# A decoder block with gated linear attention: the matmuls of one attention level issued bank by bank in two visits, in place of all four banks in turn in one

## The chip, the cores and the metric

The kernel runs on one core of a Trainium2 chip. Its time is device time in microseconds of that core for one launch of the whole block. The core has five engines with queues of their own: TensorE (PE: its matmuls; PEld: its loads of weights), VectorE (DVE), ScalarE (ACT), GpSimd (POOL) and SyncE (SP), which here issues the DMAs. They meet at semaphores only.

## The reference

One layer on 1024 tokens of width 1024, float32. The part that the change touches is the chunked gated linear attention, 4 heads with keys of 64 and values of 128 channels:

```python
a = rmsnorm(h, ln_mix[i]);  z = a @ w_in[i]
q, k, v, g_out, g_lr, u = jnp.split(z, splits, axis=-1)
gk = jax.nn.log_sigmoid(g_lr @ w_gate_lr[i] + b_gate[i]) / GLA_GATE_NORM
...
diff = bi[:, :, :, None, :] - bi[:, :, None, :, :]       # bi: running sum of gk in the chunk
decay = jnp.exp(jnp.where(mask, diff, -jnp.inf))
attn = jnp.einsum('bhid,bhjd,bhijd->bhij', qi, ki, decay)
o = jnp.einsum('bhij,bhjv->bhiv', attn, vi) + jnp.einsum('bhid,bhdv->bhiv', qi * jnp.exp(bi), S)
```

Around it: a causal multi-scale pooling of other channels of z, an output projection, a SwiGLU feed-forward of width 2816, a sigmoid-gated embedding projection, and norms ahead of each and at the end.

## The kernel before, in words

Tokens are kept along the free axis, channels on the 128 partitions. Every large product is taken in three matmuls (`split3`, lines 1067 to 1069): high part by high part, low by high and high by low. A **unit** (`unit`) is one output tile of 128 channels by 512 tokens: 8 x 3 matmuls of 512 columns, in one of the four banks of the `proj` ring (pb0 to pb3). `v_unit` makes the values with tokens on the partitions, in 48 matmuls of 256 columns.

The input projection runs over 9 blocks of weights b, each in four units j; a place in the program is (b, j). Weights come by DMA, ScalarE makes their high part (`block_hi`), GpSimd the low part (`block_lo`, line 369), and TensorE waits for `w_lo_ready` ahead of each block.

Between units TensorE does small matmuls, called **fills**, each into one bank of the second ring, `aux` (pb4 to pb7). The table `FILLS_AFTER` names the place behind which each fill is issued; `FILL` numbers them in that order. `aux.claim(f)` waits until the bank's last content was drained, and VectorE drains the fills in the same order (`drains_after`), behind the copy of the same place's unit.

The decayed products q·k inside a chunk of 128 tokens are made by levels: **LEVELS** 64, 32, 16, 8, 4, 2 (and 1, done apart as "near"). For level `lev` VectorE writes differences of the decay into one of two halves of `scaled` (`level_diff`), ScalarE exponentiates (`exp_diff`), VectorE multiplies by k and q (`level_scale`, at j = 0 or 2), TensorE multiplies, and VectorE copies the wanted squares into `attn` by a mask (line 869). A level has four fills, n = 0 to 3, one bank each: n % 2 chooses the head of a pair, which sits on the upper or the lower 64 partitions (r), and n // 2 the half of the chunks (c). Each fill is 8 matmuls of 64 rows by 128 weight columns with 64 moving columns, float32, and the trace has two records (passes) for each float32 matmul: 64 passes a level.

Before, `level_fills` (lines 1174 to 1189) issues a level's 32 matmuls at one place, (3, 3) for the first level and then every second unit, the last at (6, 1). The innermost loop is over r, so that neighbouring matmuls use different halves of the partitions. Ahead of them stand one wait for `scaled_ready` and one claim for all four banks.

Of the kernel before, what the change touches and what calls it, by code (L numbers as in the profile page):

```python
# [36 lines left out]
NC = T // TC  # L37
C = 128
NCH = T // C
HEADS, DK, DV = 4, 64, 128  # L40
KEY, VAL = HEADS * DK, HEADS * DV
KP = KEY // P
# [8 lines left out]
LEVELS = (64, 32, 16, 8, 4, 2, 1)  # L51
NEAR = len(LEVELS) - 1
# [21 lines left out]
FILLS_AFTER[3, 1] = [("diag", 0)]  # L74
for _lev in range(NEAR):
    for _half in range(2):
        _at = (3 + (_lev + 1) // 2, 2 * ((_lev + 1) % 2) + 1)
        FILLS_AFTER[_at] = FILLS_AFTER.get(_at, []) + [(_lev, 2 * _half), (_lev, 2 * _half + 1)]
FILLS_AFTER[6, 2] = [("near", 0)]
for _j in range(4):  # L80
# [7 lines left out]
FILL = {}  # L88
# [23 lines left out]
def hybrid_block(nc, x_t, p_t, gains_in, w_in, w_gate_lr, b_gate, w_pool, w_out, w_ffn_gate, w_ffn_up,  # L112
                 w_ffn_down, w_ple_gate, w_ple_proj, consts, out):
    ctx = ExitStack()
    with ctx:
# [4 lines left out]
        def at(name, shape, offset, dt=F32):  # L120
            return nc.alloc_sbuf_tensor_at(name, shape, dt, offset=offset)
# [31 lines left out]
        scaled = at("scaled", [P, 2, KP * T], H0)  # L153
# [41 lines left out]
        def sem(name):  # L195
            return ctx.enter_context(nc.semaphore(name))
# [15 lines left out]
        def u_in(b):  # L212
# [10 lines left out]
        proj, aux = Ring("proj", 0), Ring("aux", 4)  # L223
# [13 lines left out]
        diff_ready, exp_ready, scaled_ready, exp_b_ready, q_ready = (  # L237
            sem("diff_ready"), sem("exp_ready"), sem("scaled_ready"), sem("exp_b_ready"), sem("q_ready"))
# [17 lines left out]
        def in_tile(b, j):  # L256
            return (j % 2, j // 2) if b == NB - 1 else (j // 2, j % 2)

        def out_tile(n):
            return (n % 2, n // 2) if n < 4 else (n // NC, n % NC)  # L260
# [8 lines left out]
        def ple_tile(n):  # L269
            return (n // NC, n % NC) if n < 12 else (6 + n % 2, (n - 12) // 2)  # L270

        def both(c):
            return slice(c * TC, (c + 1) * TC)
# [3 lines left out]
        def slot_of(b):  # L277
            return b % 2, b // 2
# [5 lines left out]
        def ple_slot(b):  # L284
            s = (S_GATE, S_UP)[b % 2]
            return s, FFN_USE[s] + GROUPS + b // 2
# [776 lines left out]
        def _(pe):  # L1063
            M = nc.tensor.matmul
# [40 lines left out]
            def fill(kind, n):  # L1105
                f = FILL[kind, n]
                r, c = n % 2, n // 2
                rows = slice(r * DK, (r + 1) * DK)
                if kind == "o" and n == 0:
                    pe.wait_ge(kv_step, 9)  # L1110
                    pe.wait_ge(aux.drained, f)
                elif kind == "o":
                    pass
                elif kind == "gate" and n == 0:
                    pe.wait_ge(proj.drained, 4)
                    pe.wait_ge(gate_w_landed, 16 * 3)
                elif kind == "dec" and n == 0:
                    pe.wait_ge(log_ready, 1)
                elif kind == "diag":
                    pe.wait_ge(qk_ready, 1)  # L1120
                elif kind == "near":
                    pe.wait_ge(near_ready, 1)
                elif kind == "kt" and n == 0:
                    pe.wait_ge(scaled_ready, 2 * len(LEVELS) + 1)
                elif kind == "kv" and n == 0:
                    pe.wait_ge(aux.drained, FILL["kt", 3] + 1)
                elif kind == "y":
                    pe.wait_ge(pooled_ready, 2 * (n // NC) + 2)
                    pe.wait_ge(mixer_landed, 16 * 3)
                elif kind == "ot":  # L1130
                    pe.wait_ge(o_scaled, 4 if n < 4 else 8)
                aux.claim(f)
                bank = aux.bank(f)
                if kind == "gate":
                    for j in range(2):
                        t = 2 * n + j
                        i = M(bank[:, j * KEY:(j + 1) * KEY], lr[:, t * C:(t + 1) * C], w_gl[:], start=True, stop=True)
                elif kind == "dec":
                    for j in range(4):
                        i = M(bank[:, j * C:(j + 1) * C], soft[:, 4 * (n % 2) + j, (n // 2) * P:(n // 2 + 1) * P], tri[:],  # L1140
                              start=True, stop=True)
                elif kind in ("diag", "near"):
                    sc = scaled[:, 1 if kind == "diag" else NEAR % 2, :].rearrange("p (a t c) -> p t a c", a=KP, c=C)
                    for j in range(NCH * KP):
                        i = M(bank[:, 2 * j:2 * j + 2], sc[:, j // KP, j % KP, :], head_ones[:], start=True, stop=True)  # L1145
                elif kind == "kt":
                    for j in range(4):
                        t, a = 2 * n + j // 2, j % 2
                        i = nc.tensor.transpose(bank[:, j * P:(j + 1) * P], z[:, Z_K + a, t * C:(t + 1) * C], ident[:])
                elif kind == "kv":  # L1150
                    for t in range(2 * n, min(2 * n + 2, NCH - 1)):
                        for a in range(KP):
                            for half in range(2):
                                col = ((t % 2) * KP + a) * DV
                                i = M(bank[half * DK:(half + 1) * DK, col:col + DV],
                                      k_tok[:, t, a * P + half * DK:a * P + (half + 1) * DK],
                                      v_tok[:, t, (2 * a + half) * DV:(2 * a + half + 1) * DV], start=True, stop=True)
                elif kind == "y":
                    g, c = n // NC, n % NC
                    i = M(bank[:], w_pl[:, g, :], z[:, Z_U + g, both(c)], start=True, stop=True)  # L1160
                elif kind == "o":
                    for q in range(4):
                        t, a = 2 * c + q // 2, q % 2
                        o = bank[:, q * DV:(q + 1) * DV]
                        if t:
                            M(o, z[rows, Z_Q + a, t * C:(t + 1) * C], state[rows, t, a, :], start=True, stop=False)  # L1166
                        i = M(o, attn[:, r, t, a, :], v_tok[:, t, (2 * a + r) * DV:(2 * a + r + 1) * DV],  # L1167
                              start=t == 0, stop=True)
                elif kind == "ot":
                    c, hd = n // HEADS, n % HEADS  # L1170
                    for j in range(4):
                        i = nc.tensor.transpose(bank[:, j * P:(j + 1) * P], o_tok[:, hd % 2, 4 * c + j, hd // 2, :], ident[:])
                i.then_inc(aux.filled, 1)

            def level_fills(lev):
                s, f = LEVELS[lev], FILL[lev, 0]
                pe.wait_ge(scaled_ready, 2 * (lev + 1))
                aux.claim(f + 3)
                sc = scaled[:, lev % 2, :].rearrange("p (a t c) -> p a t c", a=KP, c=C)
                for j in range(4 * KP):  # L1180
                    for c in range(NC):
                        t, a = 4 * c + j // KP, j % KP
                        for r in range(2):
                            rows = slice(r * DK, (r + 1) * DK)
                            right = sc[rows, a, t, :].rearrange("p (n s) -> p n s", s=2 * s)[:, :, s:2 * s]
                            i = M(aux.bank(f + 2 * c + r)[:, j * C // 2:(j + 1) * C // 2], sc[rows, a, t, :], right,  # L1186
                                  start=True, stop=True)
                            if j == 4 * KP - 1:
                                i.then_inc(aux.filled, 1)

            def fills_after(b, j):
                for kind, n in FILLS_AFTER.get((b, j), []):
                    if kind not in range(NEAR):
                        fill(kind, n)
                    elif n == 0:
                        level_fills(kind)


            pe.wait_ge(w_lo_ready[0], 1)
# [1 line left out]
            for c in range(NC):  # L1201
# [7 lines left out]
                for m in range(2):  # L1209
# [4 lines left out]
                    if c != m:  # L1214
                        spread_rms(F_NORM1, 0, c)
            fills_after(1, 3)
            for b in range(2, NB):
                s, n = slot_of(b)
                pe.wait_ge(w_lo_ready[s], n + 1)
                for j in range(4):  # L1220
# [4 lines left out]
                    else:  # L1225
                        m, c = in_tile(b, j)
# [7 lines left out]
            for b in range(4):  # L1234
                s, n = slot_of(NB + b)
                pe.wait_ge(w_lo_ready[s], n + 1)
                for j in range(4):
                    u = U_OUT + 4 * b + j
                    proj.claim(u)
                    m, c = out_tile(4 * b + j)  # L1240
# [43 lines left out]
            for pair in range(8):  # L1284
                b, ns = pair // 2, (2 * pair, 2 * pair + 1)
                s, use = ple_slot(b)
                pe.wait_ge(w_lo_ready[s], use + 1)
                for n in ns:
                    m, c = ple_tile(n)
# [16 lines left out]
                for n in ns:  # L1306
                    m, c = ple_tile(n)
# [65 lines left out]
```

## Time and profile before

| | us |
|---|---|
| median of 3 runs | 1242.96 (1242.33 to 1243.22) |
| profiled execution, its own time | 1243.22 |
| its span, first to last instruction | 1241.4 |
| mean granted TensorE clock, share of full speed | 0.988 |
| TensorE busy | 1207.3 (97%) |
| VectorE busy | 543.8 (44%) |
| ScalarE busy | 319.5 (26%) |
| GpSimd busy | 312.3 (25%) |

The 1.8 us between the execution's own time and its span lie before the first and behind the last instruction. PE's busy time holds pipelined matmuls that overlap, so what a piece costs is read from the starts, not from the busy time. The granted clock is 1.00 for 2.4 GHz and 0.50 for 1.2 GHz.

### The profile page before, as it was taken

Reading aid. Unit: us, or ns where it says so; the run is one execution under the profiler, and the core shown is the slowest. Engines: PE = TensorE matmul, PEld = TensorE weight load, DVE = VectorE, ACT = ScalarE, POOL = GpSimd, SP = SyncE. Lnnn points to the kernel's source line nnn. Section 1 sums busy time; section 2 is a strip of 40 time slices with the busy share of each in tenths; the row PEclk is TensorE's granted clock in tenths of the full one; section 3 lists DMA queues with packets and bytes.
Section 4 is the critical chain, followed back from the end, with each engine's and each line's share of the span. In section 5 each row is a group of like instructions: output and inputs, shape, how many; then the busy total and the mean of one; then the engine's idle time right before and its main releaser. Section 6 shows DMA issues by size and latency. Waiting matters only on the chain.

```text
span 1241.4 us, 14329 instructions
## 1 busy us (share of the span) xinstructions
PE 1207.3 (97%) x5856; PEld 1000.8 (81%) x5856; DVE 543.8 (44%) x727; ACT 319.5 (26%) x419; POOL 312.3 (25%) x114
## 2 busy tenths in 40 slices
PE   6999999999999999999999999999999999999994
PEld 5788999777888888888888888888888888877883
DVE  6456576527453333424242424242323333394445
ACT  7321112144333211212121211211112121274332
POOL 2111265223122030404040312121212213183103
PEclk9999999999999999999999999999999999999997
DMA  6210110005103020202010101010110202001003
GB/s 225 85 34 34 35 35 35 34 2 199 38 35 140 30 102 1 101 0 74 27 68 34 68 34 68 34 68 34 35 66 8 93 0 76 0 14 71 9 1 136
DMA packets 15126, 67.77 MB, mean 55 GB/s; under 512 B 1889, under 2 KB 2802, under 8 KB 8818
## 3 DMA queue, kind: packets, MB, share of 16 engines
q1 hardware_dynamic: 15090, 67.26, 15.1%
q8 instruction: 26, 0.43, 0.1%
q14 instruction: 10, 0.08, 0.0%
HBM read 63.06 MB, written 4.19 MB: 54 GB/s over the span
## 4 chain that ended last, share of the span: by engine, by line
PE 91%; DVE 6%; ACT 1%; DMA 1%; issue 1%; POOL 0%; SPq 0%; DVEq 0%
PE pb L1067 28%; PE pb L1068 28%; PE pb L1069 28%; PE pb L1186 1%; DVE e_lo L687 1%; PE pb L1167 1%; PE pb L1166 1%; DVE h L996 1%; PE pb L1103 1%; DMA w_raw<-in_w_in_dram 1%; DVE sums L697 1%; PE pb L1160 1%; PE pb L1145 1%; DVE sums L669 0%; PE pb L1096 0%
## 5 line engine op out<-in xcount | busy, mean ns | idle before, releaser
L369 POOL TENSOR_TENSOR w_lo<-w_raw,w_hi 128x2048 fp32r<-128x2048 f32 (+2 forms) x53 | 232.8, 4400 | 841.2 <-ACT w_hi L457 841.2
L1067 PE MATMUL pb<-f_hi,w_hi 128*128 128x512 f32 x704 | 274.5, 390 | 0.0
L1069 PE MATMUL pb<-f_hi,w_lo 128*128 128x512 f32 x704 | 273.9, 389 | 0.0
L1068 PE MATMUL pb<-f_lo,w_hi 128*128 128x512 f32 x704 | 273.9, 389 | 0.0
L996 DVE TENSOR_TENSOR h<-h,pb 128x512 f32<-128x512 f32 x176 | 119.7, 685 | 87.7 <-PE pb L1069 87.5
L1068 PEld LDWEIGHTS pb<-f_lo,w_hi 128*128 128x128 f32 x704 | 132.1, 188 | 27.6 <-issue 0.2
L1067 PEld LDWEIGHTS pb<-f_hi,w_hi 128*128 128x128 f32 x704 | 132.1, 188 | 27.6 <-issue 0.2
L1069 PEld LDWEIGHTS pb<-f_hi,w_lo 128*128 128x128 f32 x704 | 132.1, 188 | 27.5
L1067 PE MATMUL pb<-gu_hi,w_hi 128*128 128x512 f32 x352 | 137.0, 389 | 0.0
L1069 PE MATMUL pb<-gu_hi,w_lo 128*128 128x512 f32 x352 | 136.9, 389 | 0.0
L1068 PE MATMUL pb<-gu_lo,w_hi 128*128 128x512 f32 x352 | 136.9, 389 | 0.0
L457 ACT CAST w_hi<-w_raw 128x2048 fp32r<-128x2048 f32 (+2 forms) x53 | 93.7, 1789 | 160.2 <-PE pb L1069 160.0
L981 DVE TENSOR_TENSOR gate_t<-pb,rms_all 128x512 f32<-128x512 f32 x44 | 30.3, 691 | 175.8 <-PE pb L1069 175.5
L1067 PE MATMUL pb<-a_hi,w_hi 128*128 128x512 f32 x208 | 86.6, 417 | 11.0 <-POOL w_lo L369 10.6
L981 DVE TENSOR_TENSOR up_t<-pb,rms_all 128x512 f32<-128x512 f32 x44 | 30.4, 691 | 152.8 <-PE pb L1069 152.8
L600 ACT CAST gu_hi<-up_t 128x512 fp32r<-128x512 f32 x44 | 27.3, 622 | 220.6 <-DVE up_t L987 220.6
L1068 PE MATMUL pb<-a_lo,w_hi 128*128 128x512 f32 x208 | 83.0, 399 | 0.0
L1069 PE MATMUL pb<-a_hi,w_lo 128*128 128x512 f32 x208 | 82.9, 399 | 0.0
L1067 PEld LDWEIGHTS pb<-gu_hi,w_hi 128*128 128x128 f32 x352 | 66.1, 188 | 14.0 <-DVE h L996 0.3
L1068 PEld LDWEIGHTS pb<-gu_lo,w_hi 128*128 128x128 f32 x352 | 66.1, 188 | 13.7
L1069 PEld LDWEIGHTS pb<-gu_hi,w_lo 128*128 128x128 f32 x352 | 66.1, 188 | 13.7
L596 ACT ACTIVATE gate_t<-gate_t 128x512 f32<-128x512 f32 x44 | 27.8, 632 | 180.6 <-DVE gate_t L981 180.6
(149 smaller groups left out, 1632.7 us busy)
## 6 DMA issues: line engine op xcount, KB each, us to landing
w_raw<-in_w_ffn_gate_dram SPq DMA_DIRECT2D x11, 1024.0 KB, 4.7
w_raw<-in_w_ffn_up_dram SPq DMA_DIRECT2D x11, 1024.0 KB, 4.8
w_raw<-in_w_ffn_down_dram SPq DMA_DIRECT2D x11, 1024.0 KB, 4.7
w_raw<-in_w_in_dram SPq DMA_DIRECT2D x8, 1024.0 KB, 5.1
h<-in_x_t_dram SPq DMA_DIRECT2D x16, 256.0 KB, 7.0
w_raw<-in_w_out_dram SPq DMA_DIRECT2D x4, 1024.0 KB, 5.8
h<-in_x_t_dram SPq DMA_DIRECT2D x8, 512.0 KB, 5.2
w_raw<-in_w_ple_gate_dram SPq DMA_DIRECT2D x4, 1024.0 KB, 5.0
```

The lines of the kernel that those rows point to most:

```text
L369: nc.gpsimd.tensor_tensor(w_lo[s][:, 0:size], w_raw[s][:, 0:size], w_hi[s][:, 0:size].bitcast(F32), ALU.subtract).then_inc(w_lo_ready[s], 1)
L457: nc.scalar.copy(w_hi[s][:, 0:size], w_raw[s][:, 0:size]).then_inc(w_hi_ready[s], 1)
L596: nc.scalar.activation(gate_t[:, n % 2, :], gate_t[:, n % 2, :], ACT.Silu).then_inc(gate_silu, 1)
L600: nc.scalar.copy(gu_hi[:, n // 2, both(n % 2)], up_t[:, n % 2, :]).then_inc(gu_hi_ready, 1)
L687: V.scalar_tensor_tensor(out=lo[:, m, both(c)], in0=h[:, m, both(c)], scalar=gains[:, gain, m:m + 1], in1=hi[:, m, both(c)].bitcast(F32), ...
L697: V.tensor_tensor(sums[:, both(c)], sums[:, both(c)], squares[:, n % 2, :], ALU.add).then_inc(sum_sem, 1)
L981: V.tensor_tensor(dst[:, n % 2, :], proj.bank(u)[:], rms_all[:, both(n % 2)], ALU.mult).then_inc(proj.drained, 1)
L996: V.tensor_tensor(h[:, m, both(c)], h[:, m, both(c)], aux.bank(F_DOWN + n)[:], ALU.add).then_inc(aux.drained, 1)
L1067: M(bank, w_h, x_h, start=start, stop=False)
L1068: M(bank, w_h, x_l, start=False, stop=False)
L1069: return M(bank, w_l, x_h, start=False, stop=stop)
L1103: M(aux.bank(f0 + 2 * c + 1)[:], ones[:], sums[:, both(c)], start=True, stop=True).then_inc(aux.filled, 1)
```

## The change

The table puts fills 0 and 1 of a level one unit earlier, at j = 0 or 2, and leaves fills 2 and 3 at the odd j. A level's fills go through the common function `fill`, which issues the 8 matmuls of one bank, all with the same r, claims that bank alone, and waits for `scaled_ready` at n = 0 only. `level_fills` is gone. VectorE's drains follow the same table, so two of them move ahead of `level_scale` of the next level.

```diff
--- before.py
+++ after.py
@@ -74,7 +74,7 @@
 FILLS_AFTER[3, 1] = [("diag", 0)]
 for _lev in range(NEAR):
     for _half in range(2):
-        _at = (3 + (_lev + 1) // 2, 2 * ((_lev + 1) % 2) + 1)
+        _at = (3 + (_lev + 1) // 2, 2 * ((_lev + 1) % 2) + _half)
         FILLS_AFTER[_at] = FILLS_AFTER.get(_at, []) + [(_lev, 2 * _half), (_lev, 2 * _half + 1)]
 FILLS_AFTER[6, 2] = [("near", 0)]
 for _j in range(4):
@@ -1109,7 +1109,7 @@
                 if kind == "o" and n == 0:
                     pe.wait_ge(kv_step, 9)
                     pe.wait_ge(aux.drained, f)
-                elif kind == "o":
+                elif kind == "o" or kind in range(NEAR) and n:
                     pass
                 elif kind == "gate" and n == 0:
                     pe.wait_ge(proj.drained, 4)
@@ -1129,6 +1129,8 @@
                     pe.wait_ge(mixer_landed, 16 * 3)
                 elif kind == "ot":
                     pe.wait_ge(o_scaled, 4 if n < 4 else 8)
+                elif n == 0:
+                    pe.wait_ge(scaled_ready, 2 * (kind + 1))
                 aux.claim(f)
                 bank = aux.bank(f)
                 if kind == "gate":
@@ -1170,30 +1172,18 @@
                     c, hd = n // HEADS, n % HEADS
                     for j in range(4):
                         i = nc.tensor.transpose(bank[:, j * P:(j + 1) * P], o_tok[:, hd % 2, 4 * c + j, hd // 2, :], ident[:])
+                else:
+                    s = LEVELS[kind]
+                    sc = scaled[:, kind % 2, :].rearrange("p (a t c) -> p a t c", a=KP, c=C)
+                    for j in range(4 * KP):
+                        t, a = 4 * c + j // KP, j % KP
+                        right = sc[rows, a, t, :].rearrange("p (n s) -> p n s", s=2 * s)[:, :, s:2 * s]
+                        i = M(bank[:, j * C // 2:(j + 1) * C // 2], sc[rows, a, t, :], right, start=True, stop=True)
                 i.then_inc(aux.filled, 1)
-
-            def level_fills(lev):
-                s, f = LEVELS[lev], FILL[lev, 0]
-                pe.wait_ge(scaled_ready, 2 * (lev + 1))
-                aux.claim(f + 3)
-                sc = scaled[:, lev % 2, :].rearrange("p (a t c) -> p a t c", a=KP, c=C)
-                for j in range(4 * KP):
-                    for c in range(NC):
-                        t, a = 4 * c + j // KP, j % KP
-                        for r in range(2):
-                            rows = slice(r * DK, (r + 1) * DK)
-                            right = sc[rows, a, t, :].rearrange("p (n s) -> p n s", s=2 * s)[:, :, s:2 * s]
-                            i = M(aux.bank(f + 2 * c + r)[:, j * C // 2:(j + 1) * C // 2], sc[rows, a, t, :], right,
-                                  start=True, stop=True)
-                            if j == 4 * KP - 1:
-                                i.then_inc(aux.filled, 1)
 
             def fills_after(b, j):
                 for kind, n in FILLS_AFTER.get((b, j), []):
-                    if kind not in range(NEAR):
-                        fill(kind, n)
-                    elif n == 0:
-                        level_fills(kind)
+                    fill(kind, n)
 
 
             pe.wait_ge(w_lo_ready[0], 1)
```

TensorE, first level. Before, behind the unit in pb1, the end of place (3, 3); `scaled_76` is the level's operand, pb5 and pb7 take the upper partitions (r = 0), pb6 and pb4 the lower:

```order
L1069 MATMUL pb1<-a_hi_49,w_lo1_88 128x512
L1186 MATMUL pb5<-scaled_76 128x64 [waits aux_drained,scaled_ready]
L1186 MATMUL pb6<-scaled_76 128x64
L1186 MATMUL pb7<-scaled_76 128x64
L1186 MATMUL pb4<-scaled_76 128x64
L1186 MATMUL pb5<-scaled_76 128x64
L1186 MATMUL pb6<-scaled_76 128x64
L1186 MATMUL pb7<-scaled_76 128x64
```

After, behind the unit in pb0, place (3, 2), and then behind the unit in pb1, place (3, 3):

```order
L1069 MATMUL pb0<-a_hi_49,w_lo1_88 128x512
L1181 MATMUL pb5<-scaled_76 128x64 [waits aux_drained,scaled_ready]
L1181 MATMUL pb5<-scaled_76 128x64 x7
L1181 MATMUL pb6<-scaled_76 128x64 [waits aux_drained]
L1181 MATMUL pb6<-scaled_76 128x64 x7
L1067 MATMUL pb1<-a_hi_49,w_hi1_85 128x512 [waits proj_drained]
...
L1069 MATMUL pb1<-a_hi_49,w_lo1_88 128x512
L1181 MATMUL pb7<-scaled_76 128x64 [waits aux_drained]
L1181 MATMUL pb7<-scaled_76 128x64 x7
L1181 MATMUL pb4<-scaled_76 128x64 [waits aux_drained]
L1181 MATMUL pb4<-scaled_76 128x64 x7
```

What was one run of 32 matmuls that alternate between the halves of the partitions is now four runs of 8 on one half each, with a unit between the second and the third.

VectorE at the same places, before (line 731 copies a unit out, 766 and 767 are `level_diff`, 773 and 774 `level_scale`, 869 the drains):

```order
L766 TENSOR_TENSOR scaled<-decay 128x32x32
L767 TENSOR_TENSOR scaled<-decay 128x32x32
L731 TENSOR_TENSOR z<-pb,rms_all 128x512 [waits proj_filled]
L773 TENSOR_TENSOR scaled<-scaled,z 128x32x32 [waits exp_ready]
L774 SCALAR_TENSOR_TENSOR scaled<-z,scaled 128x32x32
L731 TENSOR_TENSOR z<-pb,rms_all 128x512 [waits proj_filled]
L869 COPY_PREDICATED attn<-masks,pb 128x8x64 [waits aux_drained,diag_part,aux_filled] x4
```

And after:

```order
L766 TENSOR_TENSOR scaled<-decay 128x32x32
L767 TENSOR_TENSOR scaled<-decay 128x32x32
L731 TENSOR_TENSOR z<-pb,rms_all 128x512 [waits proj_filled]
L869 COPY_PREDICATED attn<-masks,pb 128x8x64 [waits aux_drained,diag_part,aux_filled] x2
L773 TENSOR_TENSOR scaled<-scaled,z 128x32x32 [waits exp_ready]
L774 SCALAR_TENSOR_TENSOR scaled<-z,scaled 128x32x32
L731 TENSOR_TENSOR z<-pb,rms_all 128x512 [waits proj_filled]
L869 COPY_PREDICATED attn<-masks,pb 128x8x64 [waits aux_drained,diag_part,aux_filled] x2
```

Two of the four drains now stand ahead of the next level's scaling, which is queued behind their wait for TensorE.

## Rows read from the trace of the kernel before

**Rows 1.** The page, section 4: shares of the chain of work that ended last.

```profile
PE 91%; DVE 6%; ACT 1%; DMA 1%; issue 1%; POOL 0%; SPq 0%; DVEq 0%
```

**Rows 2.** Stretches of the whole span; columns named in the second line.

```profile
core 0: us, PE busy (x) PEld busy (x) DVE busy (x) ACT busy (x) POOL busy (x), PEclk, DMA share, GB/s
...
104.00:192.00 88.00, 87.17 (x797) 80.72 (x796) 55.45 (x60) 16.88 (x9) 34.87 (x18) 0.98 0.11 37
```

**Rows 3.** Waits of TensorE between 60 and 310 us: waited for, total, times, longest.

```profile
PE pb L1067 <- POOL w_lo L369: 0.8, 1, 0.8
```

**Rows 4.** TensorE in order of time around the first level's fills: start, length.

```profile
108.91 0.39 PE L1068 MATMUL pb<-a_lo,w_hi 128*128 128x512 f32 x1
109.14 0.39 PE L1069 MATMUL pb<-a_hi,w_lo 128*128 128x512 f32 x1
109.45 3.79 PE L1186 MATMUL pb<-scaled 64*128 64x64 f32 x64
113.17 0.50 PE L1067 MATMUL pb<-a_hi,w_hi 128*128 128x512 f32 x1
113.51 0.39 PE L1068 MATMUL pb<-a_lo,w_hi 128*128 128x512 f32 x1
```

**Rows 5.** Weight loads in the first 50 ns of those fills.

```profile
109.45 0.19 PEld L1186 LDWEIGHTS pb<-scaled 64*128 64x128 f32 x2 [0.35 <-issue]
```

**Rows 6.** The line of the level fills: ns min/median/max, first and last start.

```profile
L1186 PEld LDWEIGHTS pb<-scaled x384: 182/188/188, 109.5 to 191.2; 64*128 64x128 f32 x192
...
  DVE attn L869: 16.2, 6
```

**Rows 7.** TensorE around the decay fills: full height, 128 columns.

```profile
78.82 3.73 PE L1140 MATMUL pb<-tri,soft 128*128 128x128 f32 x32
82.31 0.48 PE L1067 MATMUL pb<-a_hi,w_hi 128*128 128x512 f32 x1
```

**Rows 8.** TensorE around the last N=2 fills: full height, two columns.

```profile
197.35 3.63 PE L1145 MATMUL pb<-head_ones,scaled 128*128 128x2 f32 x32
200.84 0.36 PE L1067 MATMUL pb<-w_hi,a_hi 128*128 128x256 f32 x1
```

**Rows 9.** Lines of other fills: 17 rows, 64-column weights, 128- and 512-column streams.

```profile
L1137 PE MATMUL pb<-w_gl,lr x16: 374/374/478, 51.7 to 55.0; 17*128 17x256 f32 x16
...
L1155 PEld LDWEIGHTS pb<-v_tok,k_tok x56: 132/137/137, 230.4 to 240.8; 128*64 128x64 f32 x56
...
L1140 PE MATMUL pb<-tri,soft x32: 270/275/275, 78.8 to 82.3; 128*128 128x128 f32 x32
...
L1160 PE MATMUL pb<-z,w_pl x16: 592/592/697, 214.5 to 242.5; 128*128 128x512 f32 x16
```

**Rows 10.** Stretches by granted clock (PEclk); columns as in rows 2.

```profile
55.70:58.90 3.20, 3.20 (x9) 2.50 (x8) 0.43 (x1) 2.72 (x2) 0.00 (x0) 0.50 0.00 0
93.20:96.50 3.30, 3.30 (x32) 3.26 (x30) 0.69 (x1) 0.00 (x0) 0.00 (x0) 1.00 0.00 0
96.60:99.90 3.30, 3.30 (x10) 2.72 (x11) 2.72 (x2) 0.00 (x0) 0.00 (x0) 0.50 0.00 0
154.60:158.10 3.50, 3.50 (x64) 3.50 (x64) 0.69 (x1) 0.00 (x0) 0.00 (x0) 1.00 0.02 5
...
171.70:175.00 3.30, 2.46 (x41) 2.33 (x38) 1.46 (x3) 0.00 (x0) 2.81 (x1) 1.00 0.00 0
175.10:178.40 3.30, 3.30 (x17) 3.30 (x17) 3.30 (x6) 0.00 (x0) 1.02 (x1) 0.50 0.86 290
...
202.40:205.70 3.30, 3.30 (x17) 3.30 (x17) 3.30 (x3) 3.28 (x3) 2.35 (x1) 0.50 0.00 0
```

**Rows 11.** TensorE, the start of the fourth and of the fifth level's fills.

```profile
154.52 0.44 PE L1186 MATMUL pb<-scaled 64*128 64x64 f32 x4
...
169.94 0.33 PE L1186 MATMUL pb<-scaled 64*128 64x64 f32 x2
```

**Rows 12.** GpSimd ahead of TensorE's one wait there.

```profile
169.60 4.91 POOL L369 TENSOR_TENSOR w_lo<-w_raw,w_hi 128x2048 fp32r<-128x2048 f32 x1 [0.55 <-ACT w_hi L457]
```

## The prediction, made before the changed kernel ran

> **What bounds the kernel now.** I read the views in this order. First the chain of waits [rows 1]: 91% of it is TensorE, so what lengthens TensorE's queue lengthens the kernel unless TensorE is waiting at that place. Then the stretch in which the change lies [rows 2]: from 104 to 192 us TensorE is busy for 87.17 of 88.00 us, VectorE for 55.45, ScalarE for 16.88 and GpSimd for 34.87. Then TensorE's waits by cause [rows 3]: the only one of that stretch is 0.8 us for GpSimd's low part of block 6. VectorE, for its part, waits 16.2 us in six pieces for the level fills [rows 6]. So the question is how long TensorE takes over the fills, and at which clock; a later or earlier drain matters only if it comes near the end of TensorE's lead.
>
> **What an alternating fill costs now.** The first level's 64 passes start at 109.45 and the next unit at 113.17 [rows 4]. In a stretch wholly inside the fourth level there are 64 passes in 3.50 us [rows 10], that is 32 pairs at 0.109 us. The records say why one counts pairs: in the first 50 ns two weight loads are under way, and together they cover no more than the 0.19 us that one takes [rows 5, 6]. The two halves of the partitions work side by side. Around a level there is an edge: from the last matmul of the unit before (109.14) to the second of the next (113.51) there are 4.37 us [rows 4]. Two unit matmuls at the usual spacing (109.14 - 108.91 = 0.23) take 0.46 of it, 32 pairs 3.49, and 0.42 remain.
>
> **Term 1, the pairs are gone.** Each level still has 64 passes, but now 16 in a row use one half of the partitions. The trace has no such run. The nearest rows are passes of full height, which have no partner either: 32 passes of 128 columns take 82.31 - 78.82 = 3.49 us [rows 7], and 32 with two columns 200.84 - 197.35 = 3.49 us [rows 8]. Both are 0.109 us a pass, over a range of columns that has 64 inside it. The common part is the weight load: a load of 128 columns lasts 188 ns and one of 64 columns 137 [rows 6, 9], so 0.80 ns a column and about 0.102 us for 128. A pass therefore costs what its load costs, and the stream of the pass before lies beside it. So a lone pass is 0.109, as much as a pair now. Bounds: 0.055 below (if the pair's two loads shared one path and each took half), 0.155 above (if load and stream of the same half can't overlap: the stream of 64 columns is 0.053, from (592 - 275) ns over 384 columns [rows 9], on 0.102). I take 0.109, since both lone rows give it. A level goes from 32 to 64 steps: 32 x 0.109 x 6 levels = 20.9 us.
>
> **Term 2, where one half meets the other.** Each visit has one change from half to half (pb5 to pb6, pb7 to pb4). There the first load of the second fill can start beside the last of the first, as now in each pair: a step of 0.1 us less, 12 visits, -1.2 us. The bounds are 0 and -1.2. A claim of its own stands there now, but the bank was drained a level earlier, so it holds nothing up.
>
> **Term 3, twice as many visits.** The edge of 0.42 us is paid 12 times in place of 6: +2.5 us. The lower bound is 0 (if the edge went with the four banks), the upper is 2.5.
>
> **Term 4, the wait that goes.** GpSimd's low part of block 6 starts at 169.60 and lasts 4.91, so it ends at 174.51 [rows 12], against a fifth level that starts at 169.94 and would end near 173.7. From the fourth level's start to the fifth's there are 15.4 us [rows 11]. GpSimd's side hangs on what VectorE does behind the fourth level's last drain, and that has two masked copies fewer to wait for at that place. TensorE's side gets longer by one half visit in the middle and a second one at the end that together take 3.7 us more than one level does now. So TensorE arrives some 3 us after the weights rather than 0.8 us before: -0.8 us. The other blocks' low parts have their lead lengthened in the same way, since differences and exponentials start where they did and TensorE comes later.
>
> **Term 5, VectorE's order.** At an even j two drains now stand ahead of `level_scale`, and they wait for a visit of some 3.8 us. Behind them are queued the scaling of the next level and the copy of the next unit. The scaling is wanted two units and two visits later, and `proj` has four banks, so TensorE isn't held: 0. If the lead were gone, the price would be at most a visit, 3.8 us at a place; the busy share of VectorE in this stretch, 55.45 of 88.00 us, speaks against it.
>
> **Term 6, TensorE's clock.** The granted clock is at its upper level (1.00, 2.4 GHz) but for short stretches at the lower (0.50, 1.2 GHz) [rows 10]: at 55.7 behind fills that use 17 rows of the array [rows 9], at 96.6 behind 3.3 us of passes with two columns, at 175.1 behind half a level and the wait of 0.8, and at 202.4 behind two-column passes again [rows 8]. A whole level of paired passes, 154.60 to 158.10, was not followed by one, nor were the 128-column passes of rows 7. Lone passes of 64 rows put half as much through the array in the same time as the pairs, so they lie between what kept the clock and what lost it, and a visit of 3.6 us is as long as the stretch ahead of 96.6. Each new stretch, about 3.4 us at half speed, costs 1.7 us. There are 12 visits; between none and all of them I take half, 6: +10.2 us, bounds 0 and +20.4. The stretch at 175.1 was owed to the wait; with the wait gone it counts among the 12: -1.7 us.
>
> **Sum.** 20.9 - 1.2 + 2.5 - 0.8 + 0 + 10.2 - 1.7 = 29.9 us. The profiled execution took 1243.22 us (span 1241.4 and 1.8 outside it), 0.26 above the median of 1242.96. The change is forecast for the median: 1242.96 + 29.9 = 1272.9 us.
>
> **The rivals.**
>
> A. *Load and stream of one half don't overlap.* Then a lone pass costs 0.155 us, 384 of them 59.5 us in place of 20.9: +38.6 in place of +20.9, and the forecast becomes 1290.6, or 1301 if the thinner stream then loses the clock at all visits. For it: no row has lone passes on half the rows. Against it: at full height load (0.102) and a 128-column stream (0.106) would make 0.208, and rows 7 show 0.109. The Trainium skill has this rule in "TensorE: Matmul & The Clock Gate", Part 3 (packing small matmuls), where weight loads run beside matmuls under way only if the row group differs. By that rule the change is worse than I forecast; its first half, side by side in different groups, agrees with rows 5, and its "only" doesn't agree with the 0.109 us of rows 7.
>
> B. *The clock holds.* If passes on half the rows keep the clock, the sum is 19.7 us: 1262.7. For it: the paired fills kept it six times. Against it: 17 rows with 256 columns lost it.
>
> C. *The clock goes at every visit.* 12 stretches: +20.4, so 1283.1.
>
> D. *Not slower: a pair is two loads on one path.* Then a lone pass is 0.055 and 384 of them take 21.1, as now; the clock holds, since the stream is as dense as before; -0.8 and -1.7 stand against +2.5, so 1243.0, no change. It decides from a lone pass under about 0.061 us (2.5 us more over 384). Against it: the two loads of a pair are recorded together, not one behind the other [rows 5], and lone full-height passes take 0.109 [rows 7, 8].
>
> E. *The order within a level isn't what the trace shows as pairs*, so that the change does nothing but move fills: the same 1243 as in D, and counted there.
>
> **How the numbers follow.** The forecast with 3 to 9 new stretches at the lower clock: 0.74. A: 0.08. B (two or fewer): 0.08. C (ten or more): 0.06. D and E: 0.04. The range goes from B's 1262.7 to just above C's 1283.1, and leaves out A and D, 0.12: 1262 to 1284. A measurement of this kernel can tell about 0.2%, 2.5 us, from no change. Faster by more than that has nothing for it but a D with a free edge: 0.01. Same: 0.03. Slower: 0.96.
>
> **What would show each step right or wrong.** Term 1: the gap from a visit's first pass to the next unit, 3.4 to 3.7 us for 32 passes; near 5 us is A, below 2 us is D. Term 2: in the order of time, a pair of loads at the same moment once a visit. Term 3: the spacing around each visit is 0.4 us more than its passes. Term 4: no wait for line 369 near the fifth level. Term 5: no wait of TensorE for VectorE in the stretch. Term 6: the granted clock in stretches of some 3 us behind the visits, about six of them at 0.50. The stretch from the first level's fills to the last should grow by about as much as the whole; growth elsewhere, or another engine named as what TensorE waits for, would make the account wrong even if the time came out.

## The result: 2.5% slower, and the profile after

| | before | changed |
|---|---|---|
| median | 1242.64 us (4 runs, 1242.24 to 1243.22) | 1272.56 us (4 runs, 1272.00 to 1273.25) |
| ratio to before | | 1.0249, 95% interval 1.0234 to 1.0264 |
| span of the profiled execution | 1241.4 us | 1274.5 us |
| mean granted clock in it | 0.988 | 0.975 |

The change costs 29.9 us. The profiled execution of the changed kernel is one of three more that the median doesn't count, at 1274.45 to 1275.91 us and a granted clock of 0.975 where the counted ones have 0.976 to 0.979: it was some 3 us slower than the median, which matters where its own stretches are added up. With all seven the median would be 1273.25 us.

The page's first lines, and its chain of waits, which answer to [rows 1]:

```profile
span 1274.5 us, 14329 instructions
...
PE 1241.6 (97%) x5856; PEld 1032.0 (81%) x5856; DVE 552.8 (43%) x727; ACT 319.4 (25%) x419; POOL 309.4 (24%) x114
...
PE 92%; DVE 5%; ACT 1%; DMA 1%; issue 0%; SPq 0%; DVEq 0%
```

Still a chain of TensorE. The span in three stretches: ahead of the level fills, the fills and the units between them (this one answers to [rows 2]), and behind them. Columns as there.

```profile
0.00:104.00 104.00, 91.86 (x405) 75.02 (x406) 57.41 (x70) 40.42 (x49) 15.74 (x14) 0.95 0.29 103
104.00:224.00 120.00, 120.00 (x805) 109.81 (x804) 71.44 (x65) 16.85 (x9) 32.11 (x18) 0.87 0.08 27
224.00:1274.50 1050.50, 1029.79 (x4650) 847.18 (x4648) 423.93 (x594) 262.10 (x361) 261.52 (x82) 0.99 0.14 51
```

The middle stretch grew from 88 to 120 us, and its granted clock fell from 0.98 to 0.87. What is behind it took 1049.4 us before and 1050.5 now. So the loss is where the change is. TensorE's waits between 60 and 340 us, longest first (answers to [rows 3]):

```profile
PE pb L1067 <- DVE mix_lo L901: 1.6, 1, 1.6
```

The wait for GpSimd's low part is gone; the one that is left lies far behind the fills and was there before with 1.5 us. Nobody holds TensorE up. It is busy for all 120.00 us of the stretch and still late, so the instructions themselves take longer. TensorE in order of time around the first visit (start, length; answers to [rows 4]):

```profile
105.36 0.39 PE L1069 MATMUL pb<-a_hi,w_lo 128*128 128x512 f32 x1
105.68 3.39 PE L1181 MATMUL pb<-scaled 64*128 64x64 f32 x32
109.00 0.66 PE L1067 MATMUL pb<-a_hi,w_hi 128*128 128x512 f32 x1
109.46 0.63 PE L1068 MATMUL pb<-a_lo,w_hi 128*128 128x512 f32 x1
```

32 passes, half a level, now take 109.00 - 105.68 = 3.32 us to the next unit, against 3.72 for a whole level of 64. And the two unit matmuls behind are 0.46 us apart and not 0.34. The granted clock of stretches says why; the first is the visit, the second what follows it, and the last five are the other stretches at the lower clock among the level fills:

```profile
105.70:109.00 3.30, 3.30 (x33) 3.23 (x32) 1.43 (x2) 3.30 (x2) 0.00 (x0) 1.00 0.00 0
109.20:112.50 3.30, 3.30 (x9) 2.53 (x9) 3.30 (x2) 0.00 (x0) 3.30 (x1) 0.50 0.00 0
112.70:116.00 3.30, 3.30 (x16) 2.64 (x15) 3.22 (x2) 0.00 (x0) 1.01 (x1) 1.00 0.38 92
119.50:122.80 3.30, 3.30 (x9) 2.60 (x9) 2.96 (x3) 0.00 (x0) 0.00 (x0) 0.50 0.00 0
129.70:136.40 6.70, 6.70 (x19) 5.33 (x19) 2.97 (x3) 0.00 (x0) 0.00 (x0) 0.50 0.00 0
160.40:163.70 3.30, 3.30 (x16) 3.30 (x17) 2.97 (x3) 0.28 (x1) 0.00 (x0) 0.50 0.00 0
170.70:177.40 6.70, 6.70 (x32) 6.58 (x32) 2.96 (x3) 0.00 (x0) 0.00 (x0) 0.50 0.00 0
201.40:208.10 6.70, 6.70 (x32) 6.58 (x32) 5.71 (x5) 0.00 (x0) 3.66 (x2) 0.50 0.06 23
```

Unit matmuls start 0.43 us apart at the lower clock and 0.23 at the upper, so each microsecond of them at the lower one loses 0.46. Six stretches stand at 0.50 behind or across the visits, three of them twice as long as the one that the same part of the kernel had before (3.4 us, [rows 10]), about 31 us in all. A seventh, from 232.1 to 238.8, lies behind the level fills; the kernel before has one of 3.4 at the place that answers to it, from 202.4.

### The profile page after: what moved, and what is told of

Read it like the earlier page. It is cut to its first block, busy times and chain, and to the rows that moved or that the text cites. A ratio compares the mean times of both kernels' runs of the same rounds, so it can differ in the third digit from the quotient of the medians.

```text
span 1274.5 us, 14329 instructions
## 1 busy us (share of the span) xinstructions
PE 1241.6 (97%) x5856; PEld 1032.0 (81%) x5856; DVE 552.8 (43%) x727; ACT 319.4 (25%) x419; POOL 309.4 (24%) x114
## 4 chain that ended last, share of the span: by engine, by line
PE 92%; DVE 5%; ACT 1%; DMA 1%; issue 0%; SPq 0%; DVEq 0%
PE pb L1067 28%; PE pb L1068 28%; PE pb L1069 28%; PE pb L1181 3%; DVE e_lo L687 1%; PE pb L1169 1%; PE pb L1168 1%; DVE h L996 1%; PE pb L1103 1%; DMA w_raw<-in_w_in_dram 1%; PE pb L1147 1%; DVE sums L697 1%; PE pb L1162 1%; DVE sums L669 0%; PE pb L1096 0%; DVE mix_lo L901 0%
## 5 line engine op out<-in xcount | busy, mean ns | idle before, releaser
L1067 PE MATMUL pb<-a_hi,w_hi 128*128 128x512 f32 x208 | 90.6, 436 | 11.1 <-POOL w_lo L369 11.1
L1068 PE MATMUL pb<-a_lo,w_hi 128*128 128x512 f32 x208 | 85.9, 413 | 0.0
L1069 PE MATMUL pb<-a_hi,w_lo 128*128 128x512 f32 x208 | 85.8, 413 | 0.0
```

The source lines that it names most:

```text
L1067: M(bank, w_h, x_h, start=start, stop=False)
L1068: M(bank, w_h, x_l, start=False, stop=False)
L1069: return M(bank, w_l, x_h, start=False, stop=stop)
```

## The experiments

All were compared with the kernel before on the same chip; its medians there were 1242.65 us (first four) and 1243.48 (last three).

**1. The new places with the old alternation.** In each visit the two fills alternate between the halves of the partitions:

```diff
-        _at = (3 + (_lev + 1) // 2, 2 * ((_lev + 1) % 2) + 1)
+        _at = (3 + (_lev + 1) // 2, 2 * ((_lev + 1) % 2) + _half)
...
-            def level_fills(lev):
+            def level_fills(lev, c):
...
-                aux.claim(f + 3)
+                aux.claim(f + 2 * c + 1)
```

> The changed kernel's two visits a level, with its places, but the 16 matmuls of a visit alternate between the two halves of the partitions as they did before. Theory (what the change lost is the side-by-side work of the halves, and the clock fell because of it): passes come in pairs at 0.11 us, a visit takes about 1.9 us, the second edge of each level costs 6 x 0.35 = 2 us, the wait for block 6 (0.8) and the stretch at the lower clock behind it (1.7) are gone: within 2 us of the kernel before, 1241 to 1245. Rival (it is the places: twelve interruptions and drains ahead of the scaling): near the changed kernel, 1270.

Measured: 1244.01 us, ratio 1.0006 (0.9996 to 1.0015): no change. Its first visit in order of time:

```profile
105.52 0.39 PE L1069 MATMUL pb<-a_hi,w_lo 128*128 128x512 f32 x1
105.84 2.00 PE L1187 MATMUL pb<-scaled 64*128 64x64 f32 x32
107.77 0.50 PE L1067 MATMUL pb<-a_hi,w_hi 128*128 128x512 f32 x1
108.11 0.39 PE L1068 MATMUL pb<-a_lo,w_hi 128*128 128x512 f32 x1
```

The same 32 passes as above take 1.93 us and not 3.32. All 29.9 us of the change but 1.4 (at most 1.9 by the interval) hang on the order within a visit, and nearly none on the places, the second edge or VectorE's drains. The rival is dead. The 1.4 us can be told from the lines: from the last unit matmul ahead of the visit to the second behind it are 108.11 - 105.52 = 2.59 us, less 0.46 for two unit matmuls 2.13, so 4.26 for a level's two visits, where the same reckoning gives 4.37 - 0.46 = 3.91 for a level before [rows 4]. The second edge is 0.35 us, 2.1 for six levels, and the wait for GpSimd's line 369 fell by 0.6: 1.5. One detail missed: 0.2 us of that wait was left where none was expected.

**2. The old places, bank by bank.** One visit a level, as before, but the loops over bank and half are outside the loop over the 8 matmuls:

```diff
-                for j in range(4 * KP):
-                    for c in range(NC):
-                        t, a = 4 * c + j // KP, j % KP
-                        for r in range(2):
-                            rows = slice(r * DK, (r + 1) * DK)
+                for c in range(NC):
+                    for r in range(2):
+                        rows = slice(r * DK, (r + 1) * DK)
+                        for j in range(4 * KP):
+                            t, a = 4 * c + j // KP, j % KP
```

> The kernel before with one visit a level at the old places, but bank by bank, so that 16 passes in a row use one half. Theory: 64 lone passes a level at 0.11 less 0.33 at each of three crossings (in the changed kernel's trace a visit's two fills overlap for some three passes) = 6.1 us against 3.6 in pairs, so +15 us without the clock; each level is over 6 us of thin stream and is followed by one or two stretches at the lower clock, of which 6 to 12 cost 10 to 20 us: 1265 to 1277. Rival (places): 1243.

Measured: 1274.85 us, ratio 1.0262 (1.0245 to 1.0279). The first level:

```profile
109.37 7.09 PE L1186 MATMUL pb<-scaled 64*128 64x64 f32 x64
116.39 0.79 PE L1067 MATMUL pb<-a_hi,w_hi 128*128 128x512 f32 x1
```

7.02 us where 3.72 stood, and where 6.1 was expected; from 114.4 on it lies at the lower clock already, and its profiled run has a granted clock of 0.973. The old places with the new order are as slow as the changed kernel: 2.3 us more, with intervals of the ratios that overlap. The two kernels together say that the order is nearly all of it.

**3. One half of the partitions per visit.** The table pairs fills 0 and 2, then 1 and 3:

```diff
-        FILLS_AFTER[_at] = FILLS_AFTER.get(_at, []) + [(_lev, 2 * _half), (_lev, 2 * _half + 1)]
+        FILLS_AFTER[_at] = FILLS_AFTER.get(_at, []) + [(_lev, _half), (_lev, _half + 2)]
```

> The changed kernel, but a visit's two fills use the same half of the partitions (fills 0 and 2, then 1 and 3). Theory: the second fill can no longer run beside the tail of the first, so a visit's 32 passes take 3.6 us in place of 3.3: 12 x 0.33 = +4 us over the changed kernel, and up to 3 more from the clock: 1275 to 1280. Rival (the overlap at the crossing saves one step of 0.1 us only, or nothing): 1272.6 to 1274.

Measured: 1288.51 us (1285.38 to 1291.97), ratio 1.0368 (1.0341 to 1.0394), 16 us more than the changed kernel. The first visit:

```profile
103.83 3.78 PE L1181 MATMUL pb<-scaled 64*128 64x64 f32 x32
107.54 0.72 PE L1067 MATMUL pb<-a_hi,w_hi 128*128 128x512 f32 x1
```

3.71 us, so 0.39 more than 3.32: the size of the passes was expected, and 12 visits make 4.7 us. The clock was not, and the time lies outside the 1275 to 1280 that were expected: this run's granted clock is 0.966 over 1288.0 us. From 0.975 over 1274.5 that is 88 us at the lower level in place of 64, which at half speed would cost 12 us. The two profiled spans differ by 13.5 us, which leaves 8.8 for those 24, 0.37 for each microsecond at the lower clock; the medians differ by 15.9, which leaves 11.3. The expectation had at most 3 us for the clock. In this trace each of the twelve visits has a stretch at the lower clock across its end or within 0.5 us behind it.

**4. Twice the columns.** The changed kernel with a stream of 128 columns on the same weights; the products of the levels are not computed:

```diff
-                        right = sc[rows, a, t, :].rearrange("p (n s) -> p n s", s=2 * s)[:, :, s:2 * s]
-                        i = M(bank[:, j * C // 2:(j + 1) * C // 2], sc[rows, a, t, :], right, start=True, stop=True)
+                        i = M(bank[:, j % 4 * C:(j % 4 + 1) * C], sc[rows, a, t, :], sc[rows, a, t, :], start=True, stop=True)
```

> The changed kernel, but each matmul of the level fills streams all 128 columns instead of 64 (the products written are not those of the levels, so the attention is not computed). Weight loads are the same. Theory: a lone pass is as long as its weight load, so twice the stream is free and passes stay at 0.11 us; and with twice the work in the array per time the clock stays at its upper level behind the visits, which gives back about 12 us: 1258 to 1263, granted clock back near 0.988. Rival 1 (the pass is load plus stream): visits grow by about 12 x 1.7 us = 20: over 1280. Rival 2 (the clock falls because of the half height or the interruptions, not because the stream is thin): 1270 to 1275 and clock 0.975.

Measured: 1261.94 us (1261.16 to 1263.89), ratio 1.0158 (1.0141 to 1.0175): twice the work in the fills, and 10.6 us faster than the changed kernel. The first visit, and then stretches of a visit and what follows:

```profile
104.14 3.50 PE L1180 MATMUL pb<-scaled 64*128 64x128 f32 x32
107.56 0.50 PE L1067 MATMUL pb<-a_hi,w_hi 128*128 128x512 f32 x1
```

```profile
104.20:107.50 3.30, 3.30 (x33) 3.24 (x32) 1.43 (x2) 2.37 (x2) 0.85 (x1) 1.00 0.00 0
107.60:111.00 3.40, 3.40 (x16) 2.81 (x16) 3.33 (x2) 0.00 (x0) 3.40 (x1) 1.00 0.02 5
122.40:125.70 3.30, 3.30 (x33) 3.25 (x32) 1.42 (x2) 0.00 (x0) 0.00 (x0) 1.00 0.00 0
125.80:129.10 3.30, 3.30 (x16) 2.71 (x15) 2.97 (x3) 0.00 (x0) 0.00 (x0) 1.00 0.00 0
```

The visit takes 3.42 us, 0.10 more for 2048 columns more. So the stream lies beside something else that sets the length of a lone pass. That this is the weight load is argued from the estimate of 0.102 us for a load of 128 columns, and not tested: no run changes the columns of the weights. And the granted clock stays at 1.00 behind the visits, 0.988 over the whole run, as in the kernel before. That splits the change's 29.9 us: without the clock it would stand at 1261.94 less 12 x 0.10, 1260.7, so 18 us are passes and edges and 12 are the clock.

The split rests on medians; the profiled spans (1274.5, and 1260.5 less 1.2) give 15 for the clock in that execution.

**5. Alternating by two.** The paired visits of experiment 1, but each half gets two matmuls (four passes) in a row:

```diff
-                for j in range(4 * KP):
...
-                        for r in range(2):
+                for j0 in range(0, 4 * KP, 2):
+                    for r in range(2):
+                        for j in (j0, j0 + 1):
+                            t, a = 4 * c + j // KP, j % KP
```

> The kernel of the paired visits, but the halves alternate every two matmuls (four passes) and not at each. Theory (TensorE works ahead in its queue: at a crossing it starts the next half's passes some three passes before this half's are through, as the 3.3 us a visit of the changed kernel and the 3.7 us with one half per visit show): nearly all passes overlap, 2.0 to 2.4 us from a visit's start to the next unit; 1244 to 1250. Rival (one step of overlap at each of seven crossings): 32 x 0.11 - 7 x 0.11 + 0.15 = 2.9 us a visit, 1256 or more, clock stretches behind some visits.

Measured: 1245.24 us, ratio 1.0010 (1.0001 to 1.0019).

```profile
105.51 2.05 PE L1187 MATMUL pb<-scaled 64*128 64x64 f32 x32
107.49 0.50 PE L1067 MATMUL pb<-a_hi,w_hi 128*128 128x512 f32 x1
```

1.98 us a visit against 1.93 with strict alternation. Four passes in a row on one half are almost as good as one matmul's two, so TensorE does not keep to the order of its queue at a crossing: it starts the other half's passes while some of this half's have not begun. The traces show this directly, since they mark the pass that ends a fill and raises its semaphore. In this visit the two marked passes stand at places 28 and 32 of the queue and start as the 31st and the 32nd. In the changed kernel the first fill's last pass is the 16th in the queue and starts as the 19th, behind three passes of the second fill, in each of the 12 visits; in experiment 3, where both fills use the same half, it starts as the 16th.

**6. The same rule elsewhere: output fills by height.** The kernel before spends 10.8 and 13.2 us on its output fills, where half-height and full-height matmuls alternate in each bank. Here four banks are taken together, by height:

```diff
+            def o_fills(n0):
...
+                aux.claim(f0 + 3)
+                for q in range(4):
+                    for full in range(2):
+                        for n in range(n0, n0 + 4):
...
+                            if not full:
+                                if t:
+                                    M(o, z[rows, Z_Q + a, t * C:(t + 1) * C], state[rows, t, a, :], start=True, stop=False)
+                                continue
+                            i = M(o, attn[:, r, t, a, :], v_tok[:, t, (2 * a + r) * DV:(2 * a + r + 1) * DV],
+                                  start=t == 0, stop=True)
```

> The kernel before with another order of the output fills ('o', lines 1163 to 1168), which now take 10.8 and 13.2 us because a matmul on half the partitions and one on all of them alternate within each bank, at 0.21 us a pass. Here four banks go together: for each quarter of the bank first the half-height products of the four banks, alternating between the halves, then their four full-height ones. Theory (halves side by side at 0.11 us a pair, full height 0.11 us a pass, an edge only where the height changes): the two places take about 6 and 7 us, 11 us less; VectorE's four copies of a place come bunched, which gives back 1 to 3 us: 1231 to 1236. Rival (the 0.21 us is the accumulation or the operands, not the change of height): 1242.6.

Measured: 1237.04 us (1235.67 to 1239.34), ratio 0.9954 (0.9940 to 0.9967): faster than both kernels, and 1.0 us above the range that was expected. The two places as stretches, of the kernel before and then of this one:

```profile
248.40:259.20 10.80, 10.80 (x57) 7.89 (x56) 2.77 (x4) 4.46 (x25) 0.00 (x0) 1.00 0.00 0
264.80:278.00 13.20, 13.20 (x65) 9.41 (x65) 2.85 (x5) 9.35 (x29) 8.30 (x2) 1.00 0.00 0
```

```profile
247.20:253.50 6.30, 6.30 (x56) 5.42 (x56) 1.03 (x2) 0.63 (x1) 0.00 (x0) 1.00 0.00 0
259.20:266.00 6.80, 6.80 (x66) 5.95 (x65) 1.21 (x3) 5.72 (x5) 1.95 (x1) 1.00 0.00 0
```

24.0 us have become 13.1, for the same 120 passes. The edit does three things at once: it groups by height, pairs the half-height matmuls, and puts the passes of other banks between a square's two products, the second of which adds to the first. Which of them counts is read from the order in time, of the kernel before and then of this one:

```profile
248.18 0.39 PE L1069 MATMUL pb<-a_hi,w_lo 128*128 128x512 f32 x1
248.41 0.60 PE L1167 MATMUL pb<-v_tok,attn 128*128 128x128 f32 x4
248.94 0.48 PE L1166 MATMUL pb<-state,z 64*128 64x128 f32 x2
249.36 0.49 PE L1167 MATMUL pb<-v_tok,attn 128*128 128x128 f32 x2
249.78 0.48 PE L1166 MATMUL pb<-state,z 64*128 64x128 f32 x2
```

```profile
247.24 0.49 PE L1206 MATMUL pb<-state,z 64*128 64x128 f32 x4
247.66 1.16 PE L1208 MATMUL pb<-v_tok,attn 128*128 128x128 f32 x8
248.75 0.49 PE L1206 MATMUL pb<-state,z 64*128 64x128 f32 x4
```

Before, two half-height passes take 0.42 us up to the full-height ones that add to the same square, and those take 0.42 up to the half-height ones of the next square, which begins anew: a change of height costs the same in either direction, with an addition or without, so the addition is not the cause. In this experiment the eight full-height passes take 1.09 us, against 0.9 for eight at 0.11: the two steps next to a change last some 0.2 us each and the others 0.11. The four half-height passes ahead of them, in pairs, take the 0.42 us that two took before.

TensorE's waits show where 4 of the 11 went; the second one fell by 1.0, from 1.5 (waited for, total, times, longest):

```profile
PE pb L1172 <- DVE o_tok L895: 3.8, 1, 3.8
...
PE pb L1067 <- DVE mix_lo L901: 0.5, 1, 0.5
```

The first transposes now wait 3.8 us for VectorE's scaling, which stands behind four copies that come all at once.

**7. The scaling first.** The kernel of experiment 6, with `o_scale(0)` ahead of the copies of (8, 1):

```diff
-                    drains_after(b, j)
                     if (b, j) == (8, 1):
                         o_scale(0)
+                    drains_after(b, j)
```

> The same as the kernel with output fills by height, and VectorE scales the first half of the outputs ahead of the copies of the second half at (8, 1), in place of behind them. Theory: with the fills bunched, the first transposes at (8, 2) would otherwise wait up to 1 us for the scaling, and the scaling of the second half starts earlier: 0.5 to 2 us less than that kernel. Rival (TensorE doesn't wait there, or the second half's squares come later in exchange): the same within 0.5 us, or 0.5 us more.

Measured: 1236.15 us (1234.96 to 1237.72), ratio 0.9941 (0.9927 to 0.9954), 0.9 us below experiment 6, with ranges that overlap: the 0.5 to 2 us that were expected are not told from no change.

```profile
PE pb L1067 <- DVE mix_lo L901: 3.9, 1, 3.9
```

The wait at the transposes is gone and has come back at the output projection, 3.9 us where the kernel before has 1.5. Of the 10.9 us that the fills gave, 2.4 went into this wait. Its median is the lowest here, 7.3 us below the kernel before.

## Why the prediction was right, and which of its steps were not

The forecast was 1272.9 us, the median is 1272.56. Such a match is partly luck: two terms, 2 and 6, were off by some 3.5 us each, with opposite signs.

- **Term 1, the lone pass at 0.109 us**, held. Experiment 3 has visits of nothing but lone passes: 3.71 us for 32 and the edge within it, 0.11 a pass. The rows that decided were those of full-height passes [rows 7, 8]: a pass without a partner takes as long at half height as at full.
- **Term 2, the crossing of the halves**, failed. It stood at 0.1 us a visit, one step, with 0.1 as its bound. The visit takes 3.32 us with a crossing and 3.71 without, so a crossing gives back 0.39 us, 12 of them 4.7 where the sum had 1.2. The term took each change of half for one overlapped step, as in a pair, and gave that as its bound. TensorE works ahead by three passes there, as the marked passes under experiment 5 show. In the changed kernel's own trace one sees it as loads under way in 10 ns, among the lone passes (from 106.80) and then at the crossing (from 107.24):

```profile
106.68 0.30 PEld L1181 LDWEIGHTS pb<-scaled 64*128 64x128 f32 x2
```

```profile
107.08 0.35 PEld L1181 LDWEIGHTS pb<-scaled 64*128 64x128 f32 x4
```

Each load is 0.19 us long. Among the lone passes two of them cover 0.30 us together, so the second began 0.11 behind the first; at the crossing four are under way within 10 ns.

- **Term 3, six more edges at 0.42 us**, was right in kind and a little large. A visit of the changed kernel starts 0.32 us behind the last unit matmul (105.36 to 105.68), as before (0.31, [rows 4]), where 0.23 is usual. Experiment 1, which has the edges and not the rest, gives 0.35 us an edge by its trace, 2.1 for six. Its median alone, 1.4 us above the kernel before with an interval of -0.5 to +1.9, would not fix it. What the edge is can be seen beside experiment 6: the units use full height and the level fills half, so each visit has two changes of height. Ahead of output fills of full height the step is the usual 0.23 us (248.18 to 248.41 in the kernel before).
- **Term 4, the wait that goes**, held: no wait for line 369 near the level fills.
- **Term 5, VectorE's order**, held at 0. VectorE waits 21.1 us for the fills now, in 21 pieces, against 16.2 in 6 [rows 6], and nobody waits for VectorE there:

```profile
  DVE attn L869: 21.1, 21
```

- **Term 6, the clock**, was right in kind and too small in size. Six new stretches of 3.4 us less one old were +8.5 us. Experiment 4 puts the clock at 12 by the medians (15 in the profiled execution), and that execution has six stretches behind visits, three of them double, as much as 9 of the 12 single ones that the upper bound had. The step that missed is the length of a stretch: it was taken as 3.4 us for each. The first one, of 3.4, starts at 109.2, when its visit is over (109.00). The first of the double ones starts at 129.7, inside its visit, which goes on to 130.56:

```profile
126.84 3.79 PE L1181 MATMUL pb<-scaled 64*128 64x64 f32 x32
130.56 0.79 PE L1067 MATMUL pb<-a_hi,w_hi 128*128 128x512 f32 x1
```

  The other two double ones also start 0.8 us or more before their visit's end; of the single ones, one starts 0.3 us before it and two when it is over. In experiment 3 it is the same: the five stretches that begin 1.1 us or more before their visit's end last 6.8 us, and the seven that begin later 3.4. That the visit's tail is what lengthens them was seen, not tested. The 1.7 us that the term took back failed in its reason: it laid the stretch at 175.1 of the kernel before to the wait of 0.8 us, but experiments 6 and 7 have that wait too and a granted clock of 1.00 from 175.1 to 178.4.
- **The sum** by the runs: 18 us for passes and edges where terms 1 to 4 had 21.4, and 12 for the clock where term 6 had 8.5.

**The rivals.** A, load and stream of one half don't overlap: refuted by experiment 4, where a load of about 0.10 us and a stream of 0.106 (128 columns at 0.83 ns, from rows 9) fit together into 0.11. The rule of the Trainium skill that stood behind it ("TensorE: Matmul & The Clock Gate", Part 3: loads run beside matmuls only if the row group differs) doesn't agree with this at half height either; its other rule there, that matmuls start strictly in the order of the queue, doesn't agree with the marked passes under experiment 5: in the changed kernel three passes of the second fill start ahead of the first fill's last. B, the clock holds: refuted, and experiment 4 shows what it would have taken. C, the clock falls at every visit: not in this trace, but in that of experiment 3, at all twelve, with 24 us more at the lower clock. D, a pair is two loads on one path: refuted by experiment 2. E, only the places matter: refuted by experiments 1 and 2.

## What to carry to other kernels

Float32 matmuls like these, which use half of the array's rows, load 128 weight columns and stream 64, should be issued in alternation between the halves, one or two at a time. A loop that fills bank by bank looks tidier and nearly doubles their time, wherever the fills stand. Where half-height and full-height matmuls alternate, group them by height: 120 passes went from 24.0 to 13.1 us. And a small matmul that is bound by its weight load should be counted with what it does to the clock of the large ones behind it: here that was 12 of 30 us.

## What the runs showed of the hardware that was not expected

- TensorE works ahead in its queue at a change of row half: three passes of the next fill start before the last pass of this one. With two or four passes in a row on one half, 32 passes take 1.93 and 1.98 us; with sixteen in a row 3.32, and with all 32 on one half 3.71.
- Streaming more kept the clock. With 128 columns in place of 64 behind each weight load the granted clock went from 0.975 back to 0.988, and the kernel from 1272.6 to 1261.9 us, though the passes got 0.10 us a visit longer.
- A stretch at the lower clock that began 0.8 us or more before the end of its visit lasted 6.7 us or more at 0.50, three times; the others lasted 3.4. Experiment 3 repeats it, five times 6.8 and seven times 3.4.
- Each change between half-height and full-height matmuls costs, in either direction: the two steps next to it last 0.2 us in place of 0.11. Alternating, the passes of the output fills took 24.0 us for 120, 0.20 each; grouped by height and with the half-height ones in pairs, 0.11.
